# A two-layer encoder step: when full-array work runs between expert matmuls, and when the next layer's first weights load

## What was changed

- In a pair, the slot transposes of the next pair (for `BY_ROWS` pairs too) and all three tiles of `back` run in one group between the `up` and the `down` matmuls; `row_sums` runs in that group too, and for the pair after the next. Ahead of it `row_sums` stood between `gate` and `up`, and a `BY_ROWS` pair's transposes stood in the middle of `down`. The matmul `gather` stays between `gate` and `up`.
- Layer 2's first two units (`IN[1][0]`, `IN[1][1]`) load behind all expert units of layer 1; their splits run behind the outputs of the last pair, on VectorE the first split ahead of `add_back` and the second behind it.
- One expert unit of layer 2 loads ahead of the second block of the output projection's weights.
- `row_sums` and `slots` use 128 rows for the third tile too.

The core of the diff:

```diff
...
@@ -547,15 +548,14 @@
                         else:
                             load_unit(IN[l][2 * b + half], src_proj(W_IN[l], b, half), F)
 
-            def load_experts(l):
+            def load_experts(l, ahead):
                 attention_over = ranks_over = False
                 for i in range(MPAIRS):
                     for kind in "gud":
-                        if l == 0 and i == MPAIRS - 2 and kind == "d":
-
-                            load_in(1, range(1))
                         for half in range(2):
                             for j, U in enumerate(couple(l, i, kind, half)):
+                                if U is ahead:
+                                    continue
                                 if (U.slot >= RAW + HI and U.slot != FREE_SLOT or (l == 1 and U.slot in (4, 5))) and not attention_over:
 
                                     attention_over = True
...
@@ -568,14 +568,19 @@
                                 load_unit(U, src_moe(l, 2 * i + j, kind, half))
                 if l == 0:
 
-                    load_in(1, range(1, 2))
+                    load_in(1, range(2))
 
             for l in range(2):
                 load_in(l, range(2 * l, IN_BLOCKS[l]))
+                ahead = couple(1, 0, "g", 0)[0] if l == 1 else None
                 for b in range(OUT_BLOCKS):
+                    if b == 1 and l == 1:
+
+                        assert ahead.slot == FREE_SLOT
+                        load_unit(ahead, src_moe(1, 0, "g", 0))
                     for half in range(2):
                         load_unit(OUT[l][2 * b + half], src_proj(W_OUT[l], b, half), F)
-                load_experts(l)
+                load_experts(l, ahead)
 
                 sp.wait_ge(L["flag_ready"], BEFORE[l]["flag_ready"] + 1)
                 flag_v = sp.value_load(flag[0:1, 0:1])
...
@@ -1119,11 +1124,7 @@
                     if i + 1 < MPAIRS:
                         if i + 1 not in BY_ROWS[l]:
                             copy_slots(i + 1)
-                            slots_T(i + 1)
-                    elif l == 0:
-
-                        split_hi(IN[1][0])
-                        split_hi(IN[1][1])
+                        slots_T(i + 1)
                     act.wait_ge(L["hT_done"], B["hT_done"] + i + 1)
                     A_(hidT[:, :, :].rearrange("p k n -> p (k n)"), ps[:, 2, :], ACT.Copy).then_inc(L["hT_copied"], 1)
                     if l == 0 and i == MPAIRS - 2:
...
@@ -1131,9 +1132,11 @@
                         A_(w_f_hi[:, :, :], w_f[:, :, :], ACT.Copy).then_inc(fox["wf_hi"], 1)
                     if i + 1 < MPAIRS:
                         take_gates(i + 1)
-                        if i + 1 in BY_ROWS[l]:
-                            slots_T(i + 1)
                 outputs_hi(MPAIRS - 1)
+                if l == 0:
+
+                    split_hi(IN[1][0])
+                    split_hi(IN[1][1])
 
                 act.wait_ge(L["flag_ready"], BEFORE[l]["flag_ready"] + 1)
                 flag_v = act.value_load(flag[0:1, 0:1])
...
@@ -1604,8 +1607,9 @@
 
                     pe.wait_ge(L["h2hi"], B["h2hi"] + 5)
                     pe.wait_ge(L["pick_ready"], B["pick_ready"] + i // 2 + 2)
+                    pe.wait_ge(L["hT_copied"], B["hT_copied"] + i - 1)
                     for t in range(TILES):
-                        ins = mm(ps[:, 2, 0:2], pick[0:ROWS[t], t, i % 2 * P:i % 2 * P + P], rows_r[0:ROWS[t], t, :], start=(t == 0), stop=(t == TILES - 1))
+                        ins = mm(ps[:, 2, 0:2], pick[:, t, i % 2 * P:i % 2 * P + P], rows_r[:, t, :], start=(t == 0), stop=(t == TILES - 1))
                     ins.then_inc(L["row_sums"], 1)
 
                 def gather(i):
...
@@ -1632,8 +1636,8 @@
 
                     if i in BY_ROWS[l]:
                         pe.wait_ge(L["rows_landed"], B["rows_landed"] + 16 * (by_rows(l, i) + 1))
-                        if i >= 2:
-                            pe.wait_ge(L["x_added"], B["x_added"] + 3 * (i - 1))
+                        if i >= 3:
+                            pe.wait_ge(L["x_added"], B["x_added"] + 3 * (i - 2))
                     else:
                         pe.wait_ge(L["slots_act"], B["slots_act"] + on_pe(l, i) + 1)
                         pe.wait_ge(L["slots_dve"], B["slots_dve"] + on_pe(l, i) + 1)
...
@@ -1669,8 +1672,6 @@
                 def down(i):
                     pe.wait_ge(L["hT_copied"], B["hT_copied"] + i + 1)
                     for half in range(2):
-                        if half == 1 and i + 1 in BY_ROWS[l]:
-                            transpose_slots(i + 1)
                         pair = couple(l, i, "d", half)
                         for U in pair:
                             pe.wait_ge(raw_ready[U.slot], U.arrivals)
...
@@ -1708,31 +1709,30 @@
                     if i >= 2:
                         pe.wait_ge(L["x_added"], B["x_added"] + 3 * (i - 2) + 2)
                     into(i, "g", 0)
-                    if i + 1 in BY_ROWS[l]:
-                        row_sums(i + 1)
-                    elif i + 1 < MPAIRS:
+                    if i + 1 < MPAIRS and i + 1 not in BY_ROWS[l]:
                         gather(i + 1)
                     if i >= 1:
                         pe.wait_ge(L["hid_done"], B["hid_done"] + i)
                     into(i, "u", 1)
-                    if i >= 1:
-                        pe.wait_ge(L["pickT_ready"], B["pickT_ready"] + i)
-                        back(i - 1, (0,))
-                        pe.wait_ge(L["hT_copied"], B["hT_copied"] + i)
+                    if i + 1 < MPAIRS:
+                        transpose_slots(i + 1)
                     if i + 1 in BY_ROWS[l]:
                         pe.wait_ge(L["slot_rows"], B["slot_rows"] + by_rows(l, i + 1) + 1)
-                    elif i + 1 < MPAIRS:
-                        transpose_slots(i + 1)
+                    if i >= 1:
+                        pe.wait_ge(L["hT_copied"], B["hT_copied"] + i)
                     pe.wait_ge(L["hid_done"], B["hid_done"] + i + 1)
                     for k in range(4):
                         ins = tr(ps[:, 2, k * P:(k + 1) * P], every(hid[:, :], k, 4), ident)
                     ins.then_inc(L["hT_done"], 1)
                     if i >= 1:
-                        back(i - 1, (1,))
-                        if i + 1 < MPAIRS and i + 1 not in BY_ROWS[l]:
+                        pe.wait_ge(L["pickT_ready"], B["pickT_ready"] + i)
+                        back(i - 1, (0, 1))
+                        if i + 1 < MPAIRS:
                             pe.wait_ge(L["x_act"], B["x_act"] + i + 2)
                             pe.wait_ge(L["x_dve"], B["x_dve"] + i + 2)
                         back(i - 1, (2,))
+                    if i + 2 in BY_ROWS[l]:
+                        row_sums(i + 2)
                     if i + 1 < MPAIRS:
                         slots(i + 1)
                     if i >= 1:
...
@@ -2219,35 +2218,34 @@
                 for i in range(MPAIRS):
                     if i >= 1:
                         outputs_lo(i - 1)
-                    if i % 2 == 1 and i + 1 < MPAIRS:
-                        build_pick((i + 1) // 2)
                     if i + 1 < MPAIRS:
                         gate_pick(i + 1)
-                    if i + 1 in BY_ROWS[l]:
-                        take_rows(i + 1)
-                    elif i + 1 < MPAIRS:
-                        copy_slots(i + 1)
+                        if i + 1 not in BY_ROWS[l]:
+                            copy_slots(i + 1)
+                    if i % 2 == 0 and i + 2 < MPAIRS:
+                        build_pick((i + 2) // 2)
                     if l == 0 and i == MPAIRS - 1:
                         dve.wait_ge(fox["wf_hi"], 1)
                         v.tensor_tensor(w_f_lo[:, :, :], w_f[:, :, :], w_f_hi[:, :, :].bitcast(F32), ALU.subtract).then_inc(fox["wf_lo"], 1)
-                        split_lo(IN[1][0])
-                        split_lo(IN[1][1])
                     dve.wait_ge(units_used, matrix_end(l, i, "u"))
                     dve.wait_ge(L["silu_done"], B["silu_done"] + i + 1)
                     dve.wait_ge(L["slot_gated"], B["slot_gated"] + i + 1)
                     v.scalar_tensor_tensor(hid[:, :], hid[:, :], slot_gate[:, i % 2:i % 2 + 1], ps[:, 1, :], ALU.mult, ALU.mult).then_inc(L["hid_done"], 1)
-                    if i >= 1:
-                        add_back(i - 1, (0,))
-                    if i + 1 < MPAIRS and i + 1 not in BY_ROWS[l]:
+                    if i + 1 < MPAIRS:
                         slots_T(i + 1)
                     if i >= 1:
-                        add_back(i - 1, (1, 2))
+                        add_back(i - 1, (0, 1, 2))
+                    if i + 2 in BY_ROWS[l]:
+                        take_rows(i + 2)
                     if i + 1 < MPAIRS:
                         take_pickT(i + 1)
-                        if i + 1 in BY_ROWS[l]:
-                            slots_T(i + 1)
                 outputs_lo(MPAIRS - 1)
```

(10 more changed lines are left out.)

## The program it belongs to

```python
y = jnp.zeros_like(t)
for e in range(N_EXPERTS):                      # 16 experts, D = 1024, F = 512
    hid = jax.nn.silu(t @ w_gate[e]) * (t @ w_up[e])
    y = y + gates[:, e:e + 1] * (hid @ w_down[e])
```

## Baseline

| what | before |
|---|---|
| time, median of 3 | 910.28 us (908.55 to 910.88) |
| the profiled execution: time, span | 909.46 us, 907.6 us |
| TensorE matmul busy (PE) | 884.2 us, 97% |
| VectorE, ScalarE, GpSimd busy | 415.0, 307.5, 159.0 us |
| DMA over the span | 271.04 MB, 299 GB/s |

### Profiler output for the unedited kernel

The page is one execution under the profiler, slowest core; times in us unless marked ns, Lnnn a source line. Parts: engine busy times, 40 slices in busy tenths (PEclk is TensorE's granted clock), DMA queues, the critical chain, the costliest instruction groups (busy, mean ns, idle before and its releaser), DMA issues.

```text
span 907.6 us, 11819 instructions
## 1 busy us (share of the span) xinstructions
PE 884.2 (97%) x4556; PEld 529.0 (58%) x4556; DVE 415.0 (46%) x857; ACT 307.5 (34%) x652; POOL 159.0 (18%) x220
## 2 busy tenths in 40 slices
PE   8999989999999999999999999999999999999996
PEld 5878766785443344443678777776874334444433
DVE  6757477445222233234558644766362123323214
ACT  6554578633111111112254445675242011111110
POOL 3443233310000000000321254551010000000000
PEclk9999999999999999999999999999999999999999
DMA  9845541378999999999634464445998999999994
GB/s 313 285 138 180 168 172 59 145 289 356 407 424 422 422 422 421 419 415 419 221 99 140 124 209 138 142 145 193 409 370 330 423 424 421 423 421 422 421 422 172
DMA packets 56653, 271.04 MB, mean 299 GB/s; under 512 B 5841, under 2 KB 6081, under 8 KB 32018
## 3 DMA queue, kind: packets, MB, share of 16 engines
q1 hardware_dynamic: 47698, 242.14, 67.4%
q0 software_dynamic: 8896, 28.09, 9.5%
HBM read 260.44 MB, written 9.77 MB: 298 GB/s over the span
## 4 chain that ended last, share of the span: by engine, by line
PE 88%; DMA 4%; DVE 4%; ACT 1%; issue 1%; POOL 1%; SPq 0%; DVEq 0%; ACTq 0%; POOLq 0%
PE ps L1664 23%; PE ps L1682 12%; PE ps L1162 7%; PE ps L1163 6%; PE ps L1164 6%; DMA w_extra<-in_moe_w_up 3%; PE ps L1220 2%; PE ps L1696 2%; PE ps L1221 2%; PE ps L1697 2%; PE ps L1454 2%; PE ps L1642 1%; PE ps L1320 1%; PE ps L1323 1%; PE ps L1437 1%; PE ps L1623 1%
## 5 line engine op out<-in xcount | busy, mean ns | idle before, releaser
L1664 PE MATMUL ps<-w_extra,xT 128*64 128x512 f32 x512 | 162.5, 594 | 0.0
L1664 PE MATMUL ps<-w_raw,xT 128*64 128x512 f32 x320 | 141.9, 594 | 1.2 <-DMA w_extra<-in_moe_w_up 1.2
L1789 DVE TENSOR_TENSOR w_lo<-w_raw,w_hi 128x2048 fp32r<-128x2048 f32 x31 | 70.6, 2288 | 49.4 <-ACT w_hi L803 49.4
L1664 PEld LDWEIGHTS ps<-w_raw,xT 128*64 128x64 f32 x320 | 43.2, 137 | 72.5 <-issue 72.5
L1664 PE MATMUL ps<-w_more,xT 128*64 128x512 f32 x192 | 85.1, 595 | 0.0
L1682 PE MATMUL ps<-w_extra,hidT 128*64 128x512 f32 x240 | 82.8, 597 | 0.5 <-ACT hidT L1128 0.5
L1664 PEld LDWEIGHTS ps<-w_extra,xT 128*64 128x64 f32 x512 | 50.2, 137 | 49.6 <-issue 49.4
L1162 PE MATMUL ps<-w_hi,hT_hi 128*128 128x512 f32 x192 | 78.1, 407 | 0.2 <-DVE hT_lo L1813 0.2
L1164 PE MATMUL ps<-w_hi,hT_lo 128*128 128x512 f32 x192 | 75.9, 395 | 0.0
L1163 PE MATMUL ps<-w_lo,hT_hi 128*128 128x512 f32 x192 | 75.9, 395 | 0.0
L1682 PE MATMUL ps<-w_raw,hidT 128*64 128x512 f32 x168 | 75.7, 597 | 0.0
(11 more groups left out here) (339 smaller groups left out, 1685.6 us busy)
## 6 DMA issues: line engine op xcount, KB each, us to landing
w_extra<-in_moe_w_up SPq DMA_DIRECT2D x35, 1024.0 KB, 16.9
w_extra<-in_moe_w_down SPq DMA_DIRECT2D x30, 1024.0 KB, 17.8
w_extra<-in_moe_w_gate SPq DMA_DIRECT2D x29, 1024.0 KB, 16.0
w_raw<-in_moe_w_gate SPq DMA_DIRECT2D x25, 1024.0 KB, 16.9
w_raw<-in_moe_w_down SPq DMA_DIRECT2D x21, 1024.0 KB, 16.3
w_raw<-in_fox_w_in SPq DMA_DIRECT2D x16, 1024.0 KB, 5.4
w_raw<-in_moe_w_up SPq DMA_DIRECT2D x15, 1024.0 KB, 12.5
w_more<-in_moe_w_up SPq DMA_DIRECT2D x14, 1024.0 KB, 19.8
```

Source lines behind the costliest of these rows:

```text
L1664: ins = mm(ps[j * CAP:(j + 1) * CAP, bank, :], xT[:, kb, j * CAP:(j + 1) * CAP], buffer(U.slot)[:, k * F:(k + 1) * F], start=(kb == 0), st ...
L1789: v.tensor_tensor(w_lo[:, U.slot, :], w_raw[:, U.slot, :], w_hi[:, U.hslot, :].bitcast(F32), ALU.subtract).then_inc(lo_ready, 1)
```

## Forecast, written ahead of the run

It took TensorE to set the pace in layer 1's experts and the weight stream to hold layer 2's. Terms: -1.0 + 1.7 + 3.2 = +3.9 us, giving 914.2 us, range 909.8 to 917.0.

## Timing with the edit

Change in run time: +0.57%.

| what | before | after |
|---|---|---|
| time, median of 5 | 910.84 us | 915.80 us (913.72 to 916.76) |
| ratio to the kernel before, 95% interval | | 1.0057 [1.0038, 1.0076] |
| the profiled execution: time, span | 909.46, 907.6 us | 916.76, 915.0 us |

The account below looks back on a forecast made before the run.

Parts of the forecast that it names:

- The main cause: Layer boundary: splits leave the last pair's shade; `add_back` comes 2.8 us later, the first norm some 5 us later.
- the slip of layer 2: Layer boundary: about 2 us of the later norm falls into filler slack; first projection and all layer 2 slip 3.2 us.
- the order on VectorE: Layer boundary: first split ahead of `add_back`, second behind it, only then the first norm; counted as 3.2 us after slack.
- The gain in layer 1: Layer 1 experts, paced by TensorE: 1.1 of 1.6 us moved work returns, so two pairs gain 0.5 us each, 1.0 us.
- The gain in layer 2: Layer 2 experts: five pairs would give 2.5 us, but TensorE only meets the weight stream earlier; counted as nothing.
- The strongest way to the other side: Layer 2: if not stream-held, its 2.5 us and up to 2.5 us of one unit's load come in; near 909.2 us.
- The last pairs: Last pair of each layer: nothing full-array covers VectorE's 748 ns making hidden values; about 0.85 us each, 1.7 us.
- its largest term: Layer boundary: the later first projection, with all of layer 2 behind it, costs 3.2 us.

## Looking back

### Why the prediction was right in its direction and short in one term

The forecast was 914.2 us, slower by 3.9; the kernel takes 915.8 against 910.84, slower by 5.0.

**The main cause** was forecast: layer 2's first two weight units are split on ScalarE and VectorE behind layer 1's last outputs instead of under its last pair, and VectorE's `add_back` and norm, which all of layer 2 waits for, come later. With the loads and splits put back alone the changed kernel took 911.72 us instead of 915.80; with them moved alone, in the kernel before, it took 915.38, beside 909.48 without the move. The boundary between the layers grew by 5.8 us in the change, and by 5.5 us with the move alone.

**Its size was the step that missed.** The forecast was 3.2 us for the slip of layer 2: a norm some 5 us later, of which filler matmuls would hide 2. So far it held: the first norm began at 448.50 us instead of 443.09, 5.4 later, and the transposes that wait for it at 449.84 instead of 446.30, 3.5 later. But the loss went on behind them: from the transposes to the first projection it took 3.35 us instead of 2.16, and from there to the projection of the third tile 8.17 instead of 7.19. The boundary, from the last `down` to that projection, grew from 25.24 to 31.06 us: 5.8. Two things were missing from the term:

- The clock. TensorE's filler matmuls end at 446.11 us; it then waited 3.73 us for the norm, and its granted clock stood at 0.50, 1.2 GHz, from 449.8 to 455.3. The sum had it at full speed. With filler matmuls up to 449.6 us the clock stayed at 1.00 and the boundary took 29.33 us, so this is 1.7 us. The Trainium skill, "TensorE: Matmul & The Clock Gate", section "Part 1: The HAM clock gate", says that the array's clock is 2.4 GHz when it has been busy and half of it when it has been idle; the trace agrees (0.50 behind the wait, 1.00 again 5.5 us later).
- GpSimd. A 128x1 operation of the norm (L637) took 3.23 us, where the first of before took 0.19; it ended at 447.75, 0.06 us behind VectorE's second split, which ran from 445.42 to 447.69. It took 3.24 us in the kernel with the splits moved alone too, and 0.19 with them put back. So the norm started at 448.50, waiting for GpSimd and not for VectorE, which stood idle for 0.80 us ahead of it; up to that much of the 5.8 is this wait. The forecast had counted the order on VectorE only. The Trainium skill, "SBUF — State Buffer", section "Who interferes with whom", says that a VectorE instruction with two SBUF inputs contends with a GpSimd instruction that reads SBUF; the split is of that kind, and the end of L637 right behind the split agrees. L637 started 0.9 us ahead of the split, which this does not explain; no run took the two apart, so this cause is not shown.

With the 1.7 us and at most 0.8 us taken off, some 3.3 us of the 5.8 are left, close to the 3.2 that the forecast counted for the order on VectorE.

**The gain in layer 1 was put too low.** Forecast: 0.5 us for each of the two pairs that a BY_ROWS pair follows, 1.0 us in all; how much of the moved work would return in the middle group was an estimate without a row behind it. In the traces the two took 53.20 us before (from the `gate` at 275.33 to that at 328.53) and 51.36 after (276.21 to 327.57), 1.84 us less. The pair ahead of them, where the first row sums now stand, grew from 28.17 to 28.48. From the first expert matmul to the last pair's `gate` the layer took 191.78 us before and 190.30 after: 1.5 us. That part of the idea works.

**The gain in layer 2 was rightly put at nothing.** There a pair went from 26.62 to 25.84 us, and yet from the first expert matmul to the last `up` half it took 199.37 us against 198.76: the waits of expert matmuls for weights rose from 1.2 us to 4.3 us. The DMA rate from the second pair on was 422 GB/s before and after. The strongest way to the other side, that the stream itself moves forward by the unit loaded ahead, did not come: the last load that fills the ring of weight slots was issued 6.55 us ahead of the first expert matmul before, 6.45 after, and the next one, which waits for TensorE's first release, 3.65 us behind it in both.

**The last pairs were rightly sized.** Forecast: 0.85 us in each layer, since nothing covers VectorE's 748 ns. From the last pair's `gate` to its `down` layer 1 took 18.19 us instead of 17.39; in layer 2, from the second half of `up`, it took 8.08 instead of 7.16. With one tile of `back` put ahead of the transposes again, the kernel took 913.7 us instead of 915.8, and by the traces 0.97 us came back in layer 1 and 0.98 in layer 2.

By stages, the changes from layer 1's experts on add up to +6.8 us in the profiled executions, at the upper end of the timed interval (0.0038 to 0.0076 of 910.84 is 3.5 to 6.9 us). So the total came nearer to the forecast than its largest term did: part of that term's miss, 2.6 us, is offset by the larger gain in layer 1, and the median execution lies below the profiled one. That layer 2 took 0.2 to 0.9 us longer than before from its first expert matmul to the last half of `up`, in the changed kernel and in the four made from it and the kernel before, was not traced to a cause. Two parts of the change have no run of their own: the unit loaded ahead, and the 128 rows of the third tile (the median row-sums matmul took 250 ns, 268 before).

### What to carry to other kernels

Work that moves out of the shade of a long stage has to be priced at the place where it lands: here two splits of 2.3 us, off the path under the last pair, stood between the last output and the next layer's norm and cost 5.8 us there. Where a wait of the tensor engine grows, check the granted clock behind it and lengthen the filler with it. Here that gave 1.7 us back in the stage and 0.7 us in the total, which is within the noise. And a faster engine gains only as far as the next limit: some 0.75 us per pair came through in layer 1 and went into waits for weights in layer 2, so the weight stream has to be looked at stage by stage before reordering for TensorE.

### What the runs showed of the hardware that was not expected

- A 128x1 operation of GpSimd grew from 0.19 to 3.23 us in the four kernels in which VectorE's 128x2048 subtraction of two SBUF tiles ran beside it, and stayed at 0.19 us in the one in which that had run earlier; that the subtraction holds it is not shown. Shorter forms of it stand in the trace of before, 1.15 and 1.29 us beside a norm of 1.28 us.
- Row sums between `gate` and `up` cost a little more than their own 0.51 us: `gate` and `up` took 13.73 us as one stretch, against 6.87 + 0.51 + 7.02 us with them between. The other 0.16 us are not shown to come from the change between the two ways of using the array, since the uninterrupted stretch of layer 1's last pair took 13.88 us before.
